# Halves for quarters: where a tile's matrix products stand between the sample steps

## The chip, the cores and the metric

The kernel runs on one core of one Trainium2 chip. The metric is the device time of one execution in microseconds (us), from the first to the last work on that core. Times of single instructions come from a profiled execution.

## What is computed

One inference step of a two-layer hybrid attention encoder, for 1,024 new frames of one stream (the prompt) and 16 new frames of each of eight running streams (the samples, 128 rows together, with 2,048 cached frames each). Cut to what matters:

```python
h = rms_norm(x, norm_w)                       # (rows, 1024), rows = 1024 prompt + 128 sample
u = h @ w_in                                  # (rows, 6144)
qd, kd, vd, gd, qs, ks, vs, gs, ga, gb = split(u)
qd, kd = rope(qd), rope(kd)
# branch "da": softmax attention, two maps per head, combined with -lam
o_da = diff_attn(qd, [cache_da_k, kd], [cache_da_v, vd], lam)
# branch "sb": stick-breaking attention
#   a = sigmoid(z) * product of sigmoid(-z) over the later keys
o_sb = sb_attn(qs, [cache_sb_k, ks], [cache_sb_v, vs])
y_da = rms_norm(o_da, subln_w) * (1 - lam_init) * silu(gd)
y_sb = o_sb * silu(gs)
x = x + (sigmoid(ga) * (y_da @ w_proj_da) + sigmoid(gb) * (y_sb @ w_proj_sb)) @ w_out
```

The prompt attends to itself (causal by chunk or by frame), the samples to their caches and their own 16 frames. All of it is in float32; the projections are computed as three matrix products of high and low halves.

## The kernel before

Each layer has two phases. `phase_mix` does the norm, the input projection and all attention; `phase_merge` does gates, projections and the residual. The change concerns `phase_mix`.

**Products.** The projection has 12 blocks of 512 columns (`NBLK`), in the order `ORDER`; in each block nine tiles of 128 rows (`NT`; the sample rows first). Tile number n = block x 9 + tile, 0 to 107. A tile is 24 matmuls of 128 x 512 into one PSUM bank (L552): eight slices of the contraction, three products each (high x high, high x low, low x high). The token `mm n p` stands for quarter p of tile n, that is six matmuls, and uses the weights of quarter p of the block. Behind a tile, `evac` empties its bank (ScalarE; for blocks 0 and 1 VectorE; for blocks 6 and 7 both, with VectorE's multiplication L918 last). The first quarter of tile n waits until tile n-2's bank is free.

**Weights.** `load_w` brings a quarter of a block's weights (512 KB) by SP's queue into one of two raw buffers, and `split` makes the high half (ScalarE, L697) and the low half (VectorE, L908) in one of five slots. The slot of a quarter is freed by the last product of an earlier block that used it. In each block the products of the first tile wait for their quarter's low half. The load two quarters on is issued when a split is done.

**Sample items.** 16 items, eight streams of branch da (items 0 to 7) and then of sb (8 to 15). An item's steps on TensorE are: `scores` (128 small matmuls, L571) and `new_scores` (L581); after the softmax or the sigmoids and the scan on ScalarE and VectorE, five rounds of `prob_t` (transposing probabilities; L590 for the 16 new keys, L594 for 512 cached keys) and `values` (L604, L611); in the end `select` (two matmuls of a small sum, L617). Between prob_t and values ScalarE copies the transposed probabilities out of PSUM; between the last values and select VectorE scales the result (L959 to L962 for da, L964 for sb). Keys and values of the caches are loaded by POOL's queue, whose waits are in order too: the loads of the next item's keys are issued behind a load of values that waits for the item before to finish its last values step. VectorE transposes the keys in place, four pieces per item (L923).

**Order.** All of this is one list, `mix_plan`. Every step has a hand-written position, in units of one tile of products; the list is sorted by position (steps of equal position keep the order in which they were added) and each engine's program is the list cut to the steps that it takes part in. So an engine's queue is in order, and a step that waits holds up what is behind it. Only TensorE takes part in `mm`. Items start at 17.9 + 3.87 s for da and then every 5.25 tiles. Tiles from 92 (`TILES_ALONE`) on are dealt out among the prompt's attention steps, by counts of quarters (`FILL`).

Of the kernel before, what the change touches and what calls it, by code (L numbers as in the profile page):

```python
# [22 lines left out]
NT = (SEQ + DEC_BATCH * DEC_SEQ) // P  # L23
# [50 lines left out]
WP = KC // 2  # L74
# [10 lines left out]
def attention_steps():  # L85

    steps, r = [], 0  # L90

    def add(*step):
        steps.append(step)

    def rounds(kind, *what):
        nonlocal r
        add(kind, *what, r)
        r += 1

    def merged(*lists):  # L100


        total = max(len(x) for x in lists)
        for k in range(total):
            for x in lists:
                for call in x[k * len(x) // total:(k + 1) * len(x) // total]:
                    call[0](*call[1:])

    def slice_in(a):
        return [(rounds, "slice_t", a, which, half) for which in range(2) for half in range(2)]  # L110

    def scores(n, m):
        add("scores", n, m)
        if n < NP_T:
            add("max", n, m)

    def values(n):
        add("values", n)
        add("out", n)

    merged(slice_in(0))
    for m in range(2):
        scores(0, m)
        add("functions", 0, m)
    for n in range(ITEMS):
        if n == NP_T - 1:
            merged(slice_in(1))
        add("weights", n)
        if n + 1 < ITEMS:
            for m in range(2):  # L130
                scores(n + 1, m)
                add("functions", n + 1, m)
        if n:
            values(n - 1)
        merged([(rounds, "prob_t", n, u, j) for u in range(1 if n < NP_T else 2) for j in range((n % NP_T + 4) // 4)])
    values(ITEMS - 1)
    return steps, r
# [8 lines left out]
def mix_plan():  # L146

    plan = []

    def at(pos, *token):  # L150
        plan.append((pos, len(plan), token))

    starts = [17.9 + 3.87 * s for s in range(DEC_BATCH)]
    starts += [starts[-1] + 3.87 + 5.25 * s for s in range(DEC_BATCH)]
    for n in range(NBLK * NT):
        for p in range(WP):
            at(n + p / WP, "mm", n, p)
        alone = n < TILES_ALONE - 1
        at(n + (1.05 if alone else 0.97), "evac", n)
        at(n + (1.30 if alone else 0.98), "store", n)  # L160
    at(0.45, "lam", 0)
    for i in range(NT):
        at(i - 2.2, "load_x", i)
        at(i - 1.9, "norm", i)
        at(i - 0.95, "ht", i)
        at(i - 0.90, "take", i)
    for n in range(NBLK * WP):
        b, p = n // WP, n % WP
        if b == 0:
            pos = -1.6 + 0.3 * p  # L170
        elif p == 0:
            pos = 0.6 if b == 1 else (b - 1) * NT + 1.6
        else:
            pos = b * NT - 1 + (p - 1) / WP + 0.26 if p < WP - 1 else b * NT + 0.3
        at(pos, "split", n)
        if n + 2 < NBLK * WP:
            at(pos + 0.02, "load_w", n + 2)
    for s, base in enumerate(starts):
        da = s < DEC_BATCH
        lag, gap = (1.4, 0.52) if da else (2.2, 0.68)  # L180
        prev = starts[s - 1] if s else 0.0
        at(prev + 0.35 if s else 2.0, "load_k", s)
        for piece in range(NPIECE):
            at(12.0 + piece if s == 0 else prev + 1.25 + piece * (base - prev - 1.9) / NPIECE, "key_t", s, piece)
        at(11.5 if s == 0 else prev - 0.5, "load_q", s)
        at(base - 0.6, "query_t", s)
        at(base, "scores", s)
        at(base + 0.05, "new_scores", s)
        at(base + 0.25, "new_take", s)
        if da:  # L190
            at(base + 0.27, "max", s)
        at(base + 0.55, "functions", s)
        if not da:
            at(base + 1.1, "scan", s)
        first = base + lag
        for r in range(PVR):
            at(first + r * gap, "prob_t", s, r)
            at(first + r * gap + 0.2, "prob_take", s, r)
            at(first + r * gap + 0.5, "values", s, r)
        end = first + (PVR - 1) * gap + 0.5  # L200
        at(end + 0.10, "scale", s)
        at(end + 0.25, "select", s)
        at(end + 0.35, "out", s)
        at(end + 0.55, "store_o", s)
        if s == 0:
            at(18.55, "load_v", 0, 1)
            at(18.56, "load_v", 0, 2)
            at(19.35, "load_vn", 0)
        at(first + gap + 0.55, "load_v", s, 3)
        at(first + 2 * gap + 0.55, "load_v", s, 4)  # L210
        if s + 1 < ITEMS_S:
            at(first + 0.55, "load_vn", s + 1)
            at(first + 3 * gap + 0.55, "load_v", s + 1, 1)
            at(first + 4 * gap + 0.55, "load_v", s + 1, 2)
    at(starts[-1] + 0.8, "prompt_first", 0)
    plan.sort()
    early = [token for pos, _, token in plan if pos < TILES_ALONE]
    late = [token for pos, _, token in plan if pos >= TILES_ALONE]
    assert all(token[0] in ("mm", "evac", "store", "split", "load_w") for token in late)
    steps, _ = attention_steps()  # L220
    for h in range(1, NC + 1):
        for step in steps:
            quarters = FILL.get(step[:4] if step[0] in ("slice_t", "prob_t") else step, 0)
            while late and (quarters or late[0][0] != "mm"):
                token = late.pop(0)
                quarters -= token[0] == "mm"
                early.append(token)
            early.append(("prompt", h, step))
    return early + late


def phase_mix(nc, l, dram, const):
    scope, sbuf, psum = open_scope(nc, l)
    HD = HEAD_DIM
    PLAN = mix_plan()
    STEPS, ROUNDS = attention_steps()
    COPIER = [r % 2 for r in range(ROUNDS)]
# [1205 lines left out]
```

## Time and profile before

| | |
|---|---|
| median of 3 runs | 2951.37 us |
| lowest, highest | 2948.59, 2952.73 us |
| profiled execution | 2951.81 us |
| its span, first to last instruction | 2950.0 us |
| granted TensorE clock, mean | 0.955 of full speed |
| TensorE matmul busy | 2669.5 us (90%) |
| VectorE busy | 1594.3 us (54%) |
| ScalarE busy | 891.8 us (30%) |

The span is what the rows below divide. In the first layer the sample items run from about 140 to 790 us, in the second from about 1614 to 2262 us. In the rows, PE is TensorE, DVE VectorE, ACT ScalarE; each matmul row gives its start, its modelled duration (matmuls are pipelined, so starts are what to subtract), the line, and in brackets the idle time of the engine before it with what ended it.

### The profile page before, as it was taken

The numbers are of one execution on the slowest core, as the hardware profiler recorded it, in microseconds if no ns is written. First come the engines' busy times: TensorE is split into PE (matmuls) and PEld (weight loads), VectorE is DVE, ScalarE is ACT, GpSimd is POOL, SyncE is SP. The second block draws the span as 40 slices with busy tenths as digits, with TensorE's granted clock in tenths as the row PEclk, the third lists the DMA queues.
The fourth block names the chain that finished last, engine by engine and source line by source line (L and its number), as shares of the span: only waits on it lengthen the run. The fifth ranks groups of instructions, "written<-read, shape, count | busy, mean of one in ns | idle before, by whom it ended". The sixth has DMA issues, their size and how long they took to land. (4 is left out here: it accounts for less than half of the span.)

```text
span 2950.0 us, 50400 instructions
## 1 busy us (share of the span) xinstructions
PE 2669.5 (90%) x21040; PEld 2038.8 (69%) x21040; DVE 1594.3 (54%) x2127; ACT 891.8 (30%) x1537; POOL 263.5 (9%) x516
## 2 busy tenths in 40 slices
PE   6988999999999899689969899999999988996998
PEld 5766777767666676568757667777676666765787
DVE  5634445545376676554356344455353766666553
ACT  3122223222354444311031222232223544443211
POOL 0011111111010011000000011111110100110000
PEclk9999999999999999789979899999999998998999
DMA  4377887867512111443244778878675121113442
GB/s 154 139 284 279 304 309 266 276 225 266 173 44 62 48 44 44 147 143 128 93 153 148 277 281 308 297 269 277 221 278 161 44 66 44 43 44 147 153 140 79
DMA packets 230842, 505.85 MB, mean 171 GB/s; under 512 B 39904, under 2 KB 110688, under 8 KB 214240
## 3 DMA queue, kind: packets, MB, share of 16 engines
q0 software_dynamic: 53248, 268.45, 25.0%
q1 hardware_dynamic: 177376, 234.28, 23.9%
q8 instruction: 163, 2.67, 0.4%
q14 instruction: 55, 0.45, 0.1%
HBM read 427.14 MB, written 75.50 MB: 170 GB/s over the span
## 5 line engine op out<-in xcount | busy, mean ns | idle before, releaser
L552 PE MATMUL A_acc<-A_w_hi,A_ht_hi 128*128 128x512 f32 x1728 | 728.2, 421 | 51.5 <-DVE A_w_lo L908 31.7
L552 PE MATMUL A_acc<-A_w_hi,A_ht_lo 128*128 128x512 f32 x1728 | 687.1, 398 | 0.0
L552 PE MATMUL A_acc<-A_w_lo,A_ht_hi 128*128 128x512 f32 x1728 | 686.3, 397 | 0.0
L552 PEld LDWEIGHTS A_acc<-A_w_hi,A_ht_hi 128*128 128x128 f32 x1728 | 332.2, 192 | 142.6 <-DVE A_w_lo L908 36.2
L552 PEld LDWEIGHTS A_acc<-A_w_hi,A_ht_lo 128*128 128x128 f32 x1728 | 331.3, 192 | 74.8
L552 PEld LDWEIGHTS A_acc<-A_w_lo,A_ht_hi 128*128 128x128 f32 x1728 | 333.2, 193 | 56.2
L923 DVE STREAM_TRANSPOSE A_kt<-A_kt 128x2048 f32<-128x2048 f32 x128 | 294.0, 2304 | 106.8 <-DMA A_kt<-in_cache_da_k 71.4
L518 PEld LDWEIGHTS A_ov<-A_kt,A_probs 128*128 128x128 f32 x1728 | 215.7, 201 | 69.8 <-issue 51.3
L518 PE MATMUL A_ov<-A_kt,A_probs 128*128 128x64 f32 (+1 forms) x1728 | 235.8, 290 | 10.1 <-issue 5.5
L497 PE MATMUL A_csc<-A_kt 64*128 64x512 f32 (+3 forms) x768 | 212.2, 542 | 25.6 <-ACT A_v L659 25.6
L908 DVE TENSOR_TENSOR A_w_lo<-A_w_raw,A_w_hi 128x1024 fp32r<-128x1024 f32 x96 | 115.9, 1214 | 169.1 <-ACT A_w_hi L697 168.8
L705 ACT ACTIVATE A_stage<-A_acc 128x512 f32<-128x512 f32 x180 | 107.5, 597 | 291.0 <-PE A_acc L552 284.1
L747 ACT ACTIVATE A_pt<-A_tr 128x512 f32<-128x512 f32 x128 | 76.3, 596 | 347.9 <-PE A_tr L594 347.9
L839 DVE TENSOR_TENSOR_SCAN A_fail<-A_kt 128x255 f32<-128x255 f32 (+7 forms) x128 | 172.4, 1347 | 0.3 <-issue 0.3
L497 PEld LDWEIGHTS A_csc<-A_kt 64*128 64x128 f32 x768 | 95.2, 193 | 103.3 <-issue 56.2
L697 ACT ACTIVATE A_w_hi<-A_w_raw 128x1024 fp32r<-128x1024 f32 x96 | 100.9, 1056 | 171.9 <-PE A_acc L552 112.3
L611 PE MATMUL A_ov<-A_v,A_pt 128*32 128x128 f32 x4096 | 138.9, 276 | 5.5 <-DMA A_v<-in_cache_da_v 5.0
L571 PE MATMUL A_csc<-A_kt,A_qkt 32*32 32x512 f32 x4096 | 142.9, 597 | 0.0
L611 PEld LDWEIGHTS A_ov<-A_v,A_pt 128*32 128x32 f32 x4096 | 104.4, 109 | 47.2 <-issue 46.8
L659 ACT ACTIVATE A_v<-A_csc,B_stats 128x256 f32<-128x256 f32 (+7 forms) x128 | 94.7, 740 | 133.7 <-DVE B_stats L813 131.2
L665 ACT ACTIVATE A_kt<-A_csc 128x256 f32<-128x256 f32 (+7 forms) x128 | 83.5, 652 | 165.9 <-DVE A_v L840 144.4
L959 DVE TENSOR_TENSOR A_cstats<-A_cstats 128x1 f32<-128x1 f32 x16 | 2.5, 159 | 219.9 <-PE A_ov L611 219.9
(138 smaller groups left out, 3466.0 us busy)
## 6 DMA issues: line engine op xcount, KB each, us to landing
A_kt<-in_cache_da_k POOLq DMA_DIRECT2D x64, 1024.0 KB, 11.0
A_v<-in_cache_da_v POOLq DMA_DIRECT2D x64, 1024.0 KB, 5.9
A_kt<-in_cache_sb_k POOLq DMA_DIRECT2D x64, 1024.0 KB, 12.3
A_v<-in_cache_sb_v POOLq DMA_DIRECT2D x64, 1024.0 KB, 6.3
A_w_raw<-in_w_in SPq DMA_DIRECT2D x96, 512.0 KB, 5.3
tmp_gates<-A_stage SPq DMA_DIRECT2D x72, 256.0 KB, 2.0
D_gate<-tmp_gates SPq DMA_DIRECT2D x72, 256.0 KB, 3.6
D_w_raw<-in_w_merge SPq DMA_DIRECT2D x32, 512.0 KB, 6.0
```

The lines of the kernel that those rows point to most:

```text
L497: last = nc.tensor.matmul(sc[:, m, c:e], qt_p[m * HD:(m + 1) * HD, qb * P:(qb + 1) * P], kt_p[m * HD:(m + 1) * HD, c:e], start=True, stop= ...
L518: last = nc.tensor.matmul(ov[:, cols], wt[:, u, j * P:(j + 1) * P], nat_v[a][:, j, cols], start=(j == 0), stop=(j == qb))
L552: last = nc.tensor.matmul(acc[:, acc_bank(n), :], h[:, k, rows], w[:, slot, cols], start=(k == 0 and j == 0), stop=(k == KC - 1 and j == 2))
L571: last = nc.tensor.matmul(csc[32 * c:32 * c + 32, b, :], qkt[quad, 0, o:o + 32], kt[quad, :, o:o + 32], start=(d == 0), stop=(d == 3))
L611: last = nc.tensor.matmul(ov[32 * c:32 * c + 32, 0:P], pt[:, slot, j, 32 * c:32 * c + 32], v_in[:, slot, j, c * P:(c + 1) * P], start=Fals ...
L659: nc.scalar.activation(e, z, ACT.Exp, scale=-1.0, bias=stats[n % 2][:, m:m + 1], accum_out=stats[n % 2][:, 2 + m:3 + m]).then_inc(S["p_s_f ...
L665: nc.scalar.activation(fun[:, m, 0:keys], z, ACT.Sigmoid).then_inc(S["p_raw_ready"], 1)
L697: nc.scalar.activation(w_hi[:, n % WSLOTS, :], w_raw[:, n % 2, :], ACT.Copy).then_inc(S["w_hi_done"], 1)
L705: ins = nc.scalar.activation(stage[:, n % 2, :], acc[:, acc_bank(n), :], ACT.Sigmoid if gate else ACT.Copy)
L839: step_(nc.vector.tensor_tensor_scan(out_, in_, in_, 1.0, ALU.mult, ALU.bypass))
L908: nc.vector.tensor_tensor(w_lo[:, n % WSLOTS, :], w_raw[:, n % 2, :], w_hi[:, n % WSLOTS, :].bitcast(F32), ALU.subtract).then_inc(S["w_lo_ ...
L923: nc.vector.transpose(keys, keys).then_inc(S["key_turned"], 1)
```

## The change

In the plan, a tile's quarters stood at n, n + 0.25, n + 0.5 and n + 0.75. From tile 18 on (the third block) quarters 0 and 1 now both stand at n, and quarters 2 and 3 both at n + 0.5. The first two blocks keep quarters. Nothing else is edited.

```diff
--- before.py
+++ after.py
@@ -154,7 +154,7 @@
     starts += [starts[-1] + 3.87 + 5.25 * s for s in range(DEC_BATCH)]
     for n in range(NBLK * NT):
         for p in range(WP):
-            at(n + p / WP, "mm", n, p)
+            at(n + (p // 2) / 2 if n >= 2 * NT else n + p / WP, "mm", n, p)
         alone = n < TILES_ALONE - 1
         at(n + (1.05 if alone else 0.97), "evac", n)
         at(n + (1.30 if alone else 0.98), "store", n)
```

## Rows read from the trace of the kernel before

**Rows 1.** Busy time by stretch: sum, PE, PEld, DVE, ACT, POOL, clock, DMA.
```profile
300.00:400.00 100.00, 97.73 (x1197) 73.04 (x1181) 48.72 (x45) 27.02 (x46) 12.05 (x23) 1.00 0.81 301
```

**Rows 2.** Waits of PE: us in total, times, longest us.
```profile
PE A_acc L552 <- DVE A_w_lo L908: 31.7, 11, 7.0
```

**Rows 3.** Timeline of PE, item 9's last values and select: start, us.
```profile
529.14 0.39 PE L552 MATMUL A_acc<-A_w_hi,A_ht_lo 128*128 128x512 f32 x1
529.46 1.08 PE L611 MATMUL A_ov<-A_v,A_pt 128*32 128x128 f32 x32
530.47 0.50 PE L552 MATMUL A_acc<-A_w_hi,A_ht_hi 128*128 128x512 f32 x1
530.81 0.40 PE L552 MATMUL A_acc<-A_w_lo,A_ht_hi 128*128 128x512 f32 x1
...
531.73 0.40 PE L552 MATMUL A_acc<-A_w_hi,A_ht_lo 128*128 128x512 f32 x1
532.06 0.43 PE L617 MATMUL A_ov<-A_osc,pair_sum 128*64 128x128 f32 x2
532.42 0.50 PE L552 MATMUL A_acc<-A_w_hi,A_ht_hi 128*128 128x512 f32 x1
532.76 0.39 PE L552 MATMUL A_acc<-A_w_lo,A_ht_hi 128*128 128x512 f32 x1
```

**Rows 4.** Timeline of PE: products around a prob_t alone (item 9).
```profile
521.07 0.39 PE L552 MATMUL A_acc<-A_w_hi,A_ht_lo 128*128 128x512 f32 x1
...
521.97 0.39 PE L552 MATMUL A_acc<-A_w_lo,A_ht_hi 128*128 128x512 f32 x1
```

**Rows 5.** Timeline of PE: products around values and prob_t together (item 4).
```profile
320.87 0.39 PE L552 MATMUL A_acc<-A_w_hi,A_ht_lo 128*128 128x512 f32 x1
...
322.93 0.40 PE L552 MATMUL A_acc<-A_w_lo,A_ht_hi 128*128 128x512 f32 x1
```

**Rows 6.** Timeline of PE: products around an item's first values and next prob_t.
```profile
544.81 0.40 PE L552 MATMUL A_acc<-A_w_hi,A_ht_lo 128*128 128x512 f32 x1
...
546.22 0.39 PE L552 MATMUL A_acc<-A_w_lo,A_ht_hi 128*128 128x512 f32 x1
```

**Rows 7.** Timeline of DVE beside items 9 and 10.
```profile
530.61 0.29 DVE L964 TENSOR_TENSOR A_osc<-A_ov,own 128x128 f32<-128x128 f32 x1 [2.42 <-PE A_ov L611]
...
540.60 2.31 DVE L923 STREAM_TRANSPOSE A_kt<-A_kt 128x2048 f32<-128x2048 f32 x1 [0.40 <-DMA A_kt<-in_cache_sb_k]
542.83 0.65 DVE L918 TENSOR_TENSOR A_stage<-A_acc,A_stage 128x512 f32<-128x512 f32 x1
```

**Rows 8.** Timeline of POOL: the loads of the next keys.
```profile
531.61 2.97 POOL L767 DMA_DIRECT2D A_kt<-in_cache_sb_k  x4
```

**Rows 9.** Timeline of PE: the first product of tile 62.
```profile
543.58 0.47 PE L552 MATMUL A_acc<-A_w_hi,A_ht_hi 128*128 128x512 f32 x1
```

**Rows 10.** Timeline of PE and DVE: products (45,1) and (45,3), and VectorE between.
```profile
409.07 0.50 PE L552 MATMUL A_acc<-A_w_hi,A_ht_hi 128*128 128x512 f32 x1
...
409.80 0.35 DVE L962 TENSOR_SCALAR A_osc<-A_ov,A_cstats 128x128 f32<-128x128 f32 x1
...
412.71 1.22 DVE L908 TENSOR_TENSOR A_w_lo<-A_w_raw,A_w_hi 128x1024 fp32r<-128x1024 f32 x1
...
413.98 0.50 PE L552 MATMUL A_acc<-A_w_hi,A_ht_hi 128*128 128x512 f32 x1 [1.31 <-DVE A_w_lo L908]
```

**Rows 11.** Timeline of PE: first products of (27,3), (70,1), (72,1), (72,3).
```profile
248.38 0.79 PE L552 MATMUL A_acc<-A_w_hi,A_ht_hi 128*128 128x512 f32 x1 [7.04 <-DVE A_w_lo L908]
...
617.94 0.50 PE L552 MATMUL A_acc<-A_w_hi,A_ht_hi 128*128 128x512 f32 x1
...
631.39 0.50 PE L552 MATMUL A_acc<-A_w_hi,A_ht_hi 128*128 128x512 f32 x1 [1.57 <-DVE A_w_lo L908]
...
639.49 0.80 PE L552 MATMUL A_acc<-A_w_hi,A_ht_hi 128*128 128x512 f32 x1 [4.15 <-DVE A_w_lo L908]
```

**Rows 12.** Busy time behind a wait before (67,0); columns as rows 1.
```profile
586.50:590.50 4.00, 4.00 (x11) 3.14 (x12) 4.00 (x3) 0.00 (x0) 0.00 (x0) 0.57 1.00 379
```

## The prediction

> **What bounds the kernel now.** I read the windows first. In the stretch of mix where the sample items run, TensorE is busy for 97.73 of 100 us at a granted clock of 1.00 and no other engine passes half [rows 1]; the second layer repeats the first. So here the time is TensorE's own queue: what it executes, plus the moments in which its head waits. The table of waits then says what those moments are: over both layers products waited 31.7 us for the low halves of the weights, eleven times [rows 2]. The third view is TensorE's timeline, which prices a break in the run of products. (n,p) below is quarter p of tile n; "first start" is the start of its first matmul.
>
> **What the change is, in queues.** Only TensorE's loop acts on "mm" tokens. Quarters 1 and 3 of tiles 18 to 91 move a quarter of a tile forward past any sample step between; the order on VectorE, ScalarE, SP and POOL stays, DMA issues included. Tiles 92 to 107 are dealt out by the counted fills: one weight split slides behind one quarter inside the same fill, and no order against a prompt step changes. Sorting the plan by its positions gives 146 runs of products between sample steps in tiles 18 to 91 before, 117 after. Of the 29 breaks that go, 13 join a values step to the prob_t behind it, 9 join other steps (5 values behind new_scores, 4 scores behind prob_t), and 7 put a select right behind the last values of its item (items 2, 5, 6, and 9, 11, 13, 15). Between prob_t and its values there are two quarters in both orders.
>
> **Breaks that go.** Products follow each other at 0.23 us, so a quarter is 6 x 0.23 = 1.38 us. From the last product before a break to the second after it, less 0.46, a values step costs 1.21 us (529.14 to 530.81) and a select 0.57 (531.73 to 532.76) [rows 3]; a prob_t costs 0.44 (521.07 to 521.97) [rows 4]; values and prob_t together 1.60 (320.87 to 322.93) [rows 5]. Joining the two saves 0.05. For the nine others the trace of one row does not decide: entry is 0.32 instead of 0.23 and exit 0.34 instead of 0.23 [rows 3], so a break is worth 0.05 to 0.20; I take 0.20, since the steps joined are both long. Sum: 13 x 0.05 + 9 x 0.20 = 2.4 us gained per layer, bounds 1.1 (22 x 0.05) and 4.4 (22 x 0.20).
>
> **Selects left without cover.** The select waits for VectorE's scaling of ov, which waits for the values. Today one quarter of 1.38 us stands between and hides it; seven times per layer nothing will. Sb items: the product behind the values starts at 530.47, the scaling runs 530.61 to 530.90 [rows 3, 7]. A select could start at about 530.95 and the next product 0.36 later (532.06 to 532.42), at 531.31: 0.84 after 530.47, where a covered select costs 0.57. Loss 0.27, four times: 1.1 us. Da items have four VectorE steps: the product starts at 409.07, the last scaling ends at 410.15 [rows 10], the select at 410.2, the next product at 410.57: 1.50 instead of 0.57. Loss 0.93, three times: 2.8 us. Behind the select nothing of another engine waits longer than that. Below this it could only be cheaper if VectorE answered faster than these rows; it was idle before the scaling at 530.61 for 2.42 us, so they are the fast case.
>
> **Products that arrive at a late weight or a late bank.** These waits end at a time set by VectorE and loads, whose chain starts when an item's last values are done (POOL holds the next keys' loads behind a values wait: they issue at 531.61, right after [rows 8]). What TensorE used to do between that start and the wait, and now does before or after, is lost. Per layer:
> (27,3) waited 7.04 until 248.38 [rows 11]. The values and prob_t that stood ahead of it move behind it; such a pair costs 0.95 (544.81 to 546.22) [rows 6]. Loss 0.95.
> (45,3) waited 1.31 until 413.98, for the split at 412.71 behind the scaling and maximum of the items [rows 10]. (45,1), 1.38 us, moves ahead of the chain's start. Loss 1.38, of which 0.93 is booked above as the select of item 6: 0.45.
> (62,0) needs the bank that VectorE empties at 542.83 to 543.48, behind a key transpose that waits for its DMA [rows 7]. It started at 543.58 without a wait [rows 9]; the bank was free 13.0 us after 530.47. Now (59,3) goes ahead of the values, and behind them stand the select (0.84) and eight quarters (11.0), 11.9 with nothing for the small prob_t of item 10. It waits 1.1.
> (72,1) waited 1.57 until 631.39 and (72,3) 4.15 until 639.49, that is 13.45 and 21.55 after the product behind item 11's values at 617.94 [rows 11]. Now (70,1), 1.38 us, goes ahead of those values and a 0.95 pair goes behind (72,3). Loss 2.33, of which 0.27 is booked: 2.06. The wait at (72,1) grows to about 3 us, since the select and seven quarters fill 0.84 + 9.7 of its 13.45.
> Sum 0.95 + 0.45 + 1.1 + 2.06 = 4.6 us. The other waits of products in these tiles keep the same work between start and end, and stay. Where a first prob_t of an item has one quarter less to cover the functions and the scan (items 3, 7, 9, 11, 13, 15), TensorE waits for nothing today; I book nothing, and each such place could cost at most its quarter, 1.38.
>
> **Clock.** After waits of some microseconds the granted clock drops: from 586.50, behind a wait of 2.55 us, it averages 0.57 over 4 us [rows 12], where 1.00 is the 2.4 GHz level and 0.50 the 1.2 GHz one. A new drop of that kind costs about 2 us. The one new wait of that size, at (72,1), has the fixed end of (72,3)'s wait behind it, which takes the drop in; I book nothing, and up to three drops per layer for the upper bound (three selects behind a whole scores, new_scores and values run).
>
> **Sum.** Per layer -2.4 + 1.1 + 2.8 + 4.6 = +6.1; two layers 12.2. The profiled execution took 2951.81 us, so 2964.0; it lies 0.4 above the median of the runs, which is nothing here. About 0.2% (5.9 us) is what a measurement of this kernel can tell from no change.
>
> **Rivals.** (1) The loads do not end those waits at fixed times, because they come forward with TensorE: the 4.6 vanishes and +1.5 per layer stays: 2955. For it: (62,0) has no wait today. Against: the keys' loads issue within about 1.2 us of the values' end [rows 3, 8], and the transpose behind them was waiting for data.
> (2) Faster: a break costs more than its rows, because short runs of products hold the granted clock down and longer ones would free it. It decides where 29 breaks return more than the 8.5 us of waits, that is above 0.29 us each, and is measurable above 0.40; at 0.60 the sum is 2 x (8.5 - 17.4) = -18, so 2934. Against: the clock is 1.00 with runs of six and twelve products in rows 1, and the drops I see follow waits. The Trainium skill, page "TensorE: Matmul & The Clock Gate", section "A second HAM failure mode: psum-queue depth-cycling", says that micro-idles between groups of matmuls can make the clock swing and cost throughput; that would speak for this change, and the granted clock of 1.00 across such breaks disagrees with it here.
> (3) Slower still: the longer sample stretches and waits drop the clock three more times per layer, 2 us each: 2976. For it: 0.57 behind 2.55 us of waiting. Against: most new waits are near 1 us.
>
> **How the numbers follow.** Forecast 0.55, rival 1 0.20, rival 2 0.08, rival 3 0.17. The forecast's own range is 2958 to 2970. With the bounds (break savings 4.4 and no growth at loads: 2951; smallest savings and three drops per layer: 2979) I give 2951 to 2978. Faster: rival 2, 0.08. Same (2946 to 2957.7): rival 1 and a little of the forecast, 0.21. Slower 0.71.
>
> **What would show it.** Right: select rows of items 2, 5, 6, 9, 11, 13, 15 directly behind values, with TensorE idle on VectorE's L962 or L964, some 0.4 and 1.1 us each; a wait of about 1.1 us before (62,0) on L918; the waits of products on L908 up from 31.7 to about 40 us (per layer 0.95 at (27,3), 0.7 at (45,3), 1.4 at (72,1), 1.1 at (72,3)); values and prob_t adjacent at 1.60. Wrong: fewer than half of those waits, a first start of (72,1) less than 13 us after item 11's last values, or a granted clock in the sample stretches that differs from before by more than 0.01.

## The result, and the profile after

The kernel with halves took 2959.68 us (median of 6 runs, 2956.45 to 2970.64), the kernel before 2950.58 us beside it (6 runs, 2948.59 to 2953.82). The ratio is 1.0038, with a 95% interval of 1.0024 to 1.0052: slower, by 11.2 us (7.1 to 15.3) of 2950.6 if one goes by the ratio, by 9.1 if one goes by the medians. The forecast was +12.2 us, 2964.0, with a range of 2951 to 2978. The profiled execution took 2957.32 us, its span 2955.5, which is 5.5 more than the profiled one before.

**Same bound.** The windows of the kernel after, over the stretch of [rows 1] and then over the two whole stretches in which sample items run. Columns as in [rows 1].

```profile
300.00:400.00 100.00, 97.28 (x1183) 72.61 (x1182) 47.57 (x44) 26.01 (x46) 12.12 (x23) 1.00 0.80 298
...
140.00:800.00 660.00, 617.28 (x6842) 462.34 (x6840) 298.27 (x240) 171.35 (x265) 79.48 (x124) 0.97 0.74 265
1614.00:2262.00 648.00, 608.69 (x6778) 456.07 (x6778) 296.64 (x235) 170.13 (x262) 79.48 (x124) 0.98 0.75 268
```

The two long windows of the kernel before:

```profile
140.00:800.00 660.00, 624.63 (x6860) 464.37 (x6859) 300.49 (x247) 175.06 (x270) 79.19 (x124) 0.98 0.75 266
1614.00:2262.00 648.00, 614.45 (x6803) 456.66 (x6772) 294.16 (x234) 170.78 (x261) 79.18 (x124) 0.97 0.75 268
```

TensorE is still the full engine (97.28 of 100 us) and still at 1.00. Over the long stretches the granted clock is 0.97 and 0.98; before it was 0.98 and 0.97. So in these two profiles the clock has not changed much, and what is left to look at is TensorE's waits. The table of waits of the kernel after, TensorE's rows for products, values and selects (line waited for: us in total, times, longest):

```profile
PE A_acc L552 <- DVE A_w_lo L908: 39.7, 12, 7.5
PE A_ov L604 <- DMA A_v_new<-out_v_da: 23.8, 2, 12.4
...
PE A_acc L552 <- DVE A_stage L918: 8.2, 6, 2.9
...
PE A_ov L617 <- DVE A_osc L962: 6.3, 6, 1.1
...
PE A_ov L617 <- DVE A_osc L964: 3.3, 8, 0.4
...
PE A_ov L611 <- DMA A_v<-in_cache_da_v: 3.2, 4, 1.4
```

The first row answers to [rows 2]: 31.7 has become 39.7. The L918 row of the kernel before:

```profile
PE A_acc L552 <- DVE A_stage L918: 6.6, 4, 2.6
```

The two L617 rows are new: selects waited for nothing before, and now fourteen of them wait, six of branch da at 1.1 us and eight of branch sb at 0.4 us. The two rows that name a DMA went the other way, from 26.3 and 5.0.

**A select without its cover.** TensorE's and VectorE's timelines of the kernel after: item 9's last values and select, as in [rows 3, 7], then item 5's, of branch da.

```profile
531.96 0.39 PE L552 MATMUL A_acc<-A_w_hi,A_ht_lo 128*128 128x512 f32 x1
532.28 1.08 PE L611 MATMUL A_ov<-A_v,A_pt 128*32 128x128 f32 x32
533.77 0.43 PE L617 MATMUL A_ov<-A_osc,pair_sum 128*64 128x128 f32 x2 [0.41 <-DVE A_osc L964]
534.14 0.50 PE L552 MATMUL A_acc<-A_w_hi,A_ht_hi 128*128 128x512 f32 x1
534.47 0.40 PE L552 MATMUL A_acc<-A_w_lo,A_ht_hi 128*128 128x512 f32 x1
...
533.43 0.29 DVE L964 TENSOR_TENSOR A_osc<-A_ov,own 128x128 f32<-128x128 f32 x1 [3.77 <-PE A_ov L611]
...
375.57 1.08 PE L611 MATMUL A_ov<-A_v,A_pt 128*32 128x128 f32 x32
377.71 0.43 PE L617 MATMUL A_ov<-A_osc,pair_sum 128*64 128x128 f32 x2 [1.06 <-DVE A_osc L962]
378.07 0.50 PE L552 MATMUL A_acc<-A_w_hi,A_ht_hi 128*128 128x512 f32 x1
```

In [rows 3] six products stood between the values and the select. Now the select follows the values at once, and TensorE stands still while VectorE scales. From the last product to the second one behind, less 0.46, item 9 costs 534.47 - 531.96 - 0.46 = 2.05 us where values and select apart cost 1.21 + 0.57. Item 5 stands idle for 1.06 us.

**Products that arrive at the same late event.** TensorE's waits at first products in the first layer of the kernel after, and the VectorE and POOL rows behind the one at 546.90 (compare [rows 7 to 11]).

```profile
246.75 0.79 PE L552 MATMUL A_acc<-A_w_hi,A_ht_hi 128*128 128x512 f32 x1 [7.51 <-DVE A_w_lo L908]
...
416.92 0.50 PE L552 MATMUL A_acc<-A_w_hi,A_ht_hi 128*128 128x512 f32 x1 [1.74 <-DVE A_w_lo L908]
...
546.90 0.50 PE L552 MATMUL A_acc<-A_w_hi,A_ht_hi 128*128 128x512 f32 x1 [1.48 <-DVE A_stage L918]
...
589.75 0.72 PE L552 MATMUL A_acc<-A_w_hi,A_ht_hi 128*128 128x512 f32 x1 [2.90 <-DVE A_stage L918]
...
621.45 1.08 PE L611 MATMUL A_ov<-A_v,A_pt 128*32 128x128 f32 x32
...
635.62 0.50 PE L552 MATMUL A_acc<-A_w_hi,A_ht_hi 128*128 128x512 f32 x1 [2.50 <-DVE A_w_lo L908]
...
643.89 0.80 PE L552 MATMUL A_acc<-A_w_hi,A_ht_hi 128*128 128x512 f32 x1 [5.12 <-DVE A_w_lo L908]
...
534.43 2.98 POOL L767 DMA_DIRECT2D A_kt<-in_cache_sb_k  x4
...
543.95 2.31 DVE L923 STREAM_TRANSPOSE A_kt<-A_kt 128x2048 f32<-128x2048 f32 x1 [2.12 <-DMA A_kt<-in_cache_sb_k]
546.19 0.65 DVE L918 TENSOR_TENSOR A_stage<-A_acc,A_stage 128x512 f32<-128x512 f32 x1
```

Read the last three from the top: the keys' loads issue behind item 9's values (534.43), the transpose of those keys waits 2.12 us for them, and the multiplication that empties the bank is queued behind the transpose. From VectorE's scaling to that transpose it is 543.95 - 533.43 = 10.5 us, and it was 540.60 - 530.61 = 10.0 before [rows 7]: the event comes at a nearly fixed distance behind the values, and it does not come forward with TensorE. (62,0), which waited for nothing [rows 9], waits 1.48 us. The same holds at item 11. A product could follow its last values about 1.01 us behind their start (530.47 - 529.46 in [rows 3]); from there to (72,1) it is 635.62 - 621.45 - 1.01 = 13.2 us, and it was 13.45 before [rows 11].

**What a join gives back.** TensorE's timeline of the kernel after at three kinds of joins, of each the last product ahead and the second product behind: scores, new_scores and values; values with prob_t; prob_t with scores and new_scores.

```profile
336.43 0.39 PE L552 MATMUL A_acc<-A_w_hi,A_ht_lo 128*128 128x512 f32 x1
...
342.74 0.39 PE L552 MATMUL A_acc<-A_w_lo,A_ht_hi 128*128 128x512 f32 x1
...
361.95 0.39 PE L552 MATMUL A_acc<-A_w_hi,A_ht_lo 128*128 128x512 f32 x1
...
364.00 0.40 PE L552 MATMUL A_acc<-A_w_lo,A_ht_hi 128*128 128x512 f32 x1
...
523.93 0.39 PE L552 MATMUL A_acc<-A_w_hi,A_ht_lo 128*128 128x512 f32 x1
...
529.67 0.39 PE L552 MATMUL A_acc<-A_w_lo,A_ht_hi 128*128 128x512 f32 x1
```

Scores and new_scores alone, in the timeline of the kernel before:

```profile
480.24 0.40 PE L552 MATMUL A_acc<-A_w_hi,A_ht_lo 128*128 128x512 f32 x1
...
485.55 0.40 PE L552 MATMUL A_acc<-A_w_lo,A_ht_hi 128*128 128x512 f32 x1
```

Less 0.46, scores and new_scores alone take 4.85 us. With values joined they take 5.85, against 4.85 + 1.21 = 6.06 apart: 0.21 back. With a prob_t ahead (0.44, [rows 4]) they take 5.28, against 5.29: nothing back. Values with prob_t take 1.59, where [rows 5] gave 1.60.

### The profile page after: what moved, and what is told of

Same layout as the page of the kernel before. It is cut to its first block and busy times, and to the rows that moved or that the text cites. A ratio compares the mean times of both kernels' runs of the same rounds, so it can differ in the third digit from the quotient of the medians.

```text
span 2955.5 us, 50400 instructions
## 1 busy us (share of the span) xinstructions
PE 2666.6 (90%) x21040; PEld 2043.4 (69%) x21040; DVE 1594.6 (54%) x2127; ACT 890.5 (30%) x1537; POOL 264.6 (9%) x516
## 3 DMA queue, kind: packets, MB, share of 16 engines
q0 software_dynamic: 53248, 268.45, 24.8%
## 5 line engine op out<-in xcount | busy, mean ns | idle before, releaser
L552 PE MATMUL A_acc<-A_w_hi,A_ht_hi 128*128 128x512 f32 x1728 | 719.7, 416 | 62.0 <-DVE A_w_lo L908 39.7
L908 DVE TENSOR_TENSOR A_w_lo<-A_w_raw,A_w_hi 128x1024 fp32r<-128x1024 f32 x96 | 116.1, 1215 | 175.0 <-ACT A_w_hi L697 174.6
## 6 DMA issues: line engine op xcount, KB each, us to landing
A_kt<-in_cache_da_k POOLq DMA_DIRECT2D x64, 1024.0 KB, 10.5
```

Source lines behind the costliest of these rows:

```text
L552: last = nc.tensor.matmul(acc[:, acc_bank(n), :], h[:, k, rows], w[:, slot, cols], start=(k == 0 and j == 0), stop=(k == KC - 1 and j == 2))
L908: nc.vector.tensor_tensor(w_lo[:, n % WSLOTS, :], w_raw[:, n % 2, :], w_hi[:, n % WSLOTS, :].bitcast(F32), ALU.subtract).then_inc(S["w_lo_ ...
```

## The experiments

Runs of one group share their runs of the kernel before, whose medians were 2949.66 us (23 runs, 2943.81 to 2957.12), 2952.74 (24, 2943.14 to 2957.60) and, for the last one, 2951.0 (11). "By the ratio" is (ratio - 1) x 2950.

**The change again**, in a group with the next three. No edit.

> The changed kernel once more, as the yardstick of this group. Waits account (bare selects 3.9 us per layer, late products about 3, joins -1.7): +5.5 to +7 us in a run whose clock behaves as in the profile. Clock account (some runs take extra stretches at half clock): a wide spread again, about 2956 to 2971, with a lower mean granted clock in the longer runs and a median some 9 us above the kernel before.

2960.89 us (6 runs, 2958.06 to 2970.82), ratio 1.0042 (1.0026 to 1.0059): +12.4 us by the ratio. The first measurement holds. Every run lies above the +5.5 to +7 us of the waits account. The spread is the one that the clock account expected, and the two longest runs have the lowest granted clock (0.950; the mean of the six is 0.952, that of the 23 runs of the kernel before 0.954). So this run alone does not decide between the two accounts; the next three do. Its waits of products:

```profile
PE A_acc L552 <- DVE A_w_lo L908: 37.7, 12, 7.3
...
PE A_acc L552 <- DVE A_stage L918: 7.3, 6, 2.7
```

In the first profile of this kernel they were 39.7 and 8.2. Two profiles of one kernel differ by 2.9 us here, and sums of such waits are no more exact than that.

**The seven covers put back.** The tiles whose quarter stood between an item's last values and its select keep quarters; all others have halves. Against the changed kernel:

```diff
-            at(n + (p // 2) / 2 if n >= 2 * NT else n + p / WP, "mm", n, p)
+            at(n + (p // 2) / 2 if n >= 2 * NT and n not in (29, 41, 45, 59, 70, 80, 91) else n + p / WP, "mm", n, p)
```

> Halves, but quarters in the seven tiles 29, 41, 45, 59, 70, 80, 91, so that every select has its quarter in front again. Waits account: the 3.9 us of bare selects per layer go, and with them the longer waits before (45,3), (62,0) and most of (72,1); what stays are the joins (-1.7) and the pairs moved behind (27,3) and (72,3) (+0.5 to +0.95 each): within 2 us of the kernel before. Clock account: nine of ten joins are still there, so still about +9 us with a wide spread.

2949.43 us (11 runs), ratio 0.9997 (0.9987 to 1.0007). Seven tiles of 74 return the whole loss, 11 us, while 20 of the 29 breaks per layer stay joined. Its waits of products and selects:

```profile
PE A_acc L552 <- DVE A_w_lo L908: 36.5, 12, 7.4
...
PE A_acc L552 <- DVE A_stage L918: 4.1, 4, 2.3
```

No L617 row is left, and L918 is back below its value before. L908 keeps 4.8 us of its growth. Some 3.6 us of that lie at tiles 27 and 72. Another 1.3 us lie at (45,3) in the second layer, where the profile of the kernel before shows no wait, though it has one in the first layer [rows 10]; what that profile did there is told further down.

**Those two tiles as well** (27 and 72 added to the list above).

> As the one before, with quarters in tiles 27 and 72 too, so that the pairs stand ahead of (27,3) and (72,3) again. Waits account: only the joins stay, -1.7 us per layer, so about 3 us faster than the kernel before, at the edge of what can be measured. Clock account: as slow as the full change, about +9 us.

2949.19 us (11 runs), ratio 0.9995 (0.9985 to 1.0005). Some 3 us below the kernel before were expected. L908 fell to 33.8, but the time did not follow by an amount that can be told from nothing; by the waits it should have been 2.7 us less than the run above, and the intervals are 3 us wide on either side.

**Only the seven tiles in halves**, everything else as before.

```diff
-            at(n + p / WP, "mm", n, p)
+            at(n + (p // 2) / 2 if n in (29, 41, 45, 59, 70, 80, 91) else n + p / WP, "mm", n, p)
```

> Quarters as before, and halves in the seven tiles 29, 41, 45, 59, 70, 80, 91 alone: seven bare selects per layer and hardly a join (137 runs of products, not 146). Waits account: selects 3.9, (45,3) 0.4, (62,0) 1.1 to 1.5, (72,1) and (72,3) about 1.1, joins -0.5, together +6 per layer and +12 us: at least as slow as the full change. Clock account, in which the joined stretches of sample steps are what costs: close to the kernel before, within 4 us.

2965.39 us (5 runs), ratio 1.0053 (1.0038 to 1.0068): +15.6 us. The seven tiles alone cost at least as much as the whole change. L617 waits 6.3 and 3.3 as after the change, L908 35.9, L918 7.5. With this the clock account, in which the joined steps are what costs, falls as the cause: it expected some +9 us of the two kernels that keep most joins (nothing came), and less than 4 of this one, which has hardly any (15.6 came).

**Every select bare, no product moved.** On the kernel before:

```diff
-        at(end + 0.25, "select", s)
+        at(end + 0.001, "select", s)
```

> Products in quarters as in the kernel before; only the position of each select is moved, so that all 16 stand right behind their item's last values and the quarter that hid VectorE's scaling comes after. No product moves ahead of any values. Waits account: 8 da selects x 0.93 and 8 sb selects x 0.27, 9.6 us per layer, less what later fixed waits take in (items 1, 6, 8, 10, 11: about 2.7) and less 0.2 for joins: +6 to +7 per layer, +12 to +14 us. If the price of the seven tiles lay in the products moved ahead of the values instead, this kernel would stay within 3 us of the kernel before.

2963.91 us (6 runs), ratio 1.0043 (1.0028 to 1.0058): +12.7 us, with the products in quarters. Its waits:

```profile
PE A_ov L617 <- DVE A_osc L962: 16.9, 16, 1.1
...
PE A_ov L617 <- DVE A_osc L964: 6.6, 16, 0.4
```

All 32 selects wait, each for the 1.1 or 0.4 us that the changed kernel shows at fourteen. At 0.28 and 0.93 us apiece they should cost 16 x 0.28 + 16 x 0.93 = 19.4; the waits of products for VectorE fell by 3.9 (L908 to 30.2, L918 to 4.2), which leaves 15.5, inside the interval (8.3 to 17.1).

**Selects later instead.** The change kept, and the select with what follows it moved back by a third of a tile, so that products stand ahead of it again:

```diff
-        at(end + 0.25, "select", s)
-        at(end + 0.35, "out", s)
-        at(end + 0.55, "store_o", s)
+        at(end + 0.60, "select", s)
+        at(end + 0.70, "out", s)
+        at(end + 0.90, "store_o", s)
```

> Halves as in the full change, with select, out and store of an item 0.35 of a tile later, so that a half always stands between the last values and the select. The products moved ahead of the values stay moved. Waits account: the selects' 3.9 us per layer go, but behind the item 6, 9 and 11 values TensorE still arrives early at (45,3), (62,0) and (72,1), (72,3): 1.4 to 1.9, 1.4 and 2.3, with 0.5 at (27,3) and -1.7 for joins: +4 per layer, +7 to +9 us. If bare selects were the whole of it: about -3 us.

2959.89 us (12 runs), ratio 1.0030 (1.0020 to 1.0039): +8.9 us. The bare selects are gone, no L617 row is left, and some three quarters of the loss stay:

```profile
PE A_acc L552 <- DVE A_w_lo L908: 36.5, 12, 7.8
...
PE A_acc L552 <- DVE A_stage L918: 11.5, 8, 2.4
```

L908 is up by 4.8 against before and L918 by 4.9. So late products are enough by themselves to keep the kernel slower. Part of them are this edit's own: L918 is at 8.2 after the change alone, and (45,3) waits 3.25 us in both layers here, where the change alone has 1.74 and 1.76. The run shows that late products cost; how much the change's own cost, it does not show.

**The keys' loads ahead of the values wait.** If the late products wait for keys that POOL issues too late, an earlier issue must shorten those waits. For items 9 to 15 the keys' loads go ahead of a load of values that waits for the last values of an earlier item (the keys of item 11 stood behind the wait for item 9 [rows 7, 8]); first on the changed kernel, then on the kernel before.

```diff
-        at(prev + 0.35 if s else 2.0, "load_k", s)
+        at((prev + 0.1 if s > 8 else prev + 0.35) if s else 2.0, "load_k", s)
```

> Halves as in the full change; for sb items POOL issues the next keys' loads before the load that waits for the last values, so that their chain starts at the scores (2 to 5 us earlier). Waits account: the waits before (57,0), (62,0), (67,0) on the bank and before (72,1) on the weights shrink to what VectorE's scan leaves, 5 to 6 us per layer less, and what hangs behind (72,3) moves with them: 8 to 14 us faster than the full change, 2947 to 2953. If the loads' issue does not set those waits (VectorE's own queue does, or the loads only land as fast as the values' loads let them): no change against the full change, about 2960.

> The kernel before with the same edit of POOL's order alone. Waits account: (57,0), (67,0), (72,1) lose 0.8, 2.5 and 1.4 us per layer with the half-clock stretch behind the second; 4 to 6 per layer, so 2939 to 2943. If loads of keys and values only trade places on the DMA engines: within 3 us of the kernel before, or slower by new waits of values steps on their loads.

With halves 2945.71 us (12 runs), ratio 0.9982 (0.9971 to 0.9993). With quarters 2940.36 us (7 runs, 2936.83 to 2942.50), ratio 0.9965 (0.9952 to 0.9977): faster than the kernel before by 10.3 us. That is what was expected with quarters. With halves 8 to 14 us against the change alone were expected; by the ratios (1.0038 or 1.0042 to 0.9982) it is some 17. TensorE's timeline of the kernel before at (67,0):

```profile
586.50 0.50 PE L552 MATMUL A_acc<-A_w_hi,A_ht_hi 128*128 128x512 f32 x1 [2.55 <-DVE A_stage L918]
```

POOL's timeline of the kernel with quarters and keys first, and TensorE's at (67,0) and (72,3):

```profile
528.32 2.98 POOL L767 DMA_DIRECT2D A_kt<-in_cache_sb_k  x4 [7.02 <-PE A_csc L571]
531.28 0.75 POOL L779 DMA_DIRECT2D A_v<-in_cache_sb_v  x1
...
585.35 0.50 PE L552 MATMUL A_acc<-A_w_hi,A_ht_hi 128*128 128x512 f32 x1 [1.25 <-DVE A_stage L918]
...
634.56 0.50 PE L552 MATMUL A_acc<-A_w_hi,A_ht_hi 128*128 128x512 f32 x1 [2.39 <-DVE A_w_lo L908]
```

The loads now wait only for the scores that free the keys' buffer (528.32, where [rows 8] has 531.61), and the waits at (67,0) and (72,3) fall from 2.55 and 4.15 to 1.25 and 2.39. With halves the same two fall from 2.90 and 5.12 to 1.38 and 3.46, and (62,0) waits for nothing. These waits hang on POOL's queue. The other outcome, loads of values that come later in exchange, did not show: TensorE's waits for them are 24.3 and 3.0 with quarters, 26.3 and 5.0 before.

**Best of both**: the covers put back and the keys first.

> Halves everywhere from tile 18 on except in seven tiles that cover a select (29, 41, 45, 59, 70, 80, 91), and POOL's order with the next item's key loads ahead of the load that waits for the last values. Theory A (order costs are the bare selects and the late products, joins of steps are worth almost nothing): the same as the quarters with the keys first, 2937 to 2943 us. Theory B (joins worth 0.05 to 0.20 us each, 40 of them over two layers): 3 to 5 us below that kernel, 2934 to 2937. Theory C (breaks cost more through the clock): below 2930.

2939.04 us (6 runs, 2932.31 to 2947.20), ratio 0.9952 (0.9938 to 0.9966). The interval overlaps that of quarters with keys first. A break that costs far more than its rows (the third theory) is out. The median lies where the first theory put it, but joins worth nothing and joins worth 0.05 to 0.20 us each are too close for these six runs to tell apart.

## Why the prediction was right

Forecast and measurement agree: +12.2 us against +11.2 (7.1 to 15.3) and, in the repeat, +12.4. The mechanism is the one that was forecast: selects that lose their cover, and products that arrive early at events that do not come forward. The sizes of two terms were less exact, and their errors go against each other. Term by term, for both layers, in us:

| term | forecast | first profile after | profile of the repeat |
|---|---|---|---|
| breaks joined | -4.8 | -3.4 | -3.4 |
| sb selects bare | +2.2 | +2.2 (8 x 0.28) | +2.2 |
| da selects bare | +5.6 | +5.6 (6 x 0.93) | +5.6 |
| late products | +9.2 | +9.6 (L908 +8.0, L918 +1.6) | +6.7 (L908 +6.0, L918 +0.7) |
| sum | +12.2 | +14.0 | +11.1 |

**Breaks.** The 13 joins of values with prob_t gave 0.05 each, as forecast. The nine others were the one choice that no row decided: 0.20 was taken. The five with values behind new_scores gave 0.21, the four with scores behind prob_t 0.01 or less. So 13 x 0.05 + 5 x 0.21 + 4 x 0.01 = 1.7 per layer instead of 2.4. This term was mis-sized, by a little.

**Bare selects.** Values with a bare select take 2.05 us in sb; apart, over all rows of the profile before, the two take 1.206 and 0.562 in the median. That is 0.28 more (0.27 was said). Items 5 and 6 of da measured 0.93 and 0.92 more than their steps with a covered select (0.93). This step is shown from two sides: it appears with selects moved and products left alone, and goes with the seven quarters put back.

**Late products.** Right in kind, less so one by one. (27,3) grew by 0.47 and 0.45 in the two layers, not 0.95: from (27,1) to the end of that wait it is 10.99 and 10.59 us before, 10.65 and 10.25 after, so the end came forward by 0.34. (62,0) got 1.48 and 1.46 where 1.1 was said. (72,1) grew by 0.93 and 1.81, (72,3) by 0.97 and 0.88. (45,3) grew by 0.43 in the first layer (0.45 was said) and by 1.76 in the second. Some 1.3 of that 1.76 is not the change's: in the profile before, the product came late there by itself, behind 1.39 us of idle time at a new_scores (1882.61) and a stretch of low clock, and had nothing left to wait for. (67,0), which was not in the sum, changed by +0.35 and -1.05, and (57,0) by -0.32 and -0.36.

The total on L908 was forecast at about 40 and is 39.7 in one profile, 37.7 in the other. The forecast contradicts itself here: its list of signs has 4.15 us per layer on L908, which gives 40, while the terms that entered its sum are 0.95 + 0.45 + 2.06 = 3.46, which gives 38.6. Without the 1.3 us above, the late products are 8.3 us in the first profile and 5.4 in the repeat. The run times lie between: +11.2, less 7.8 for the selects and with 3.4 for the joins given back, leaves 6.8. So 9.2 was rather too much, as was the 4.8 for the breaks, and that the sum came within 1 us is in part luck.

**Why the profiled pair shows 5.5 and not 14.** Three things outside the change differ between the two profiled executions. Waits for loads of values were 4.3 us shorter after (2.5 and 1.8, above); the larger, at item 0 of both layers, came to between 23.4 and 24.8 us in every profile of the experiments, with quarters as with halves, and the 26.3 of before stands alone. Idle time at new_scores that no release in the profile explains was 1.9 us before, 1.39 of it at 1882.61, and 0.6 after. And the second layer of the execution before had two stretches at a lower clock which the one after did not. Windows of the kernel before:

```profile
1883.00:1887.00 4.00, 4.00 (x41) 2.48 (x29) 3.01 (x5) 0.97 (x2) 2.86 (x5) 0.64 0.37 108
...
2060.45:2064.45 4.00, 4.00 (x12) 3.09 (x12) 4.00 (x3) 0.00 (x0) 0.00 (x0) 0.64 0.99 377
```

Each is 4 x (1 - 0.64) = 1.4 us of clock. 14.0 - 4.3 - 1.3 - 2.9 = 5.5, as measured, but not quite where it was measured. From the first scores of item 0 to the first transposition for the prompt (L473), the stretches that the change touches, the pair differs by 4.05 us in the first layer and by -0.30 in the second, together 3.75; the other 1.8 us lie outside. So some 2 us of this account stay unexplained. The same two stretches take 1304.5 us together in the profile before, 1296.6 and 1290.8 in those of the two kernels with covers back, which lose nothing; 1308.2 and 1306.9 in the two profiles of the changed kernel, 1314.7 with the seven tiles alone, 1309.8 with every select bare and 1303.8 with the selects later, which all lose time. Every kernel that loses time is 7 us or more above both kernels with covers back, so the loss lies in these stretches; the profile before is a long one of its kind. The medians over runs, which average such things, are the ones to compare the sum with.

**The rivals.** (1) Loads that come forward with TensorE: falls, by the 10.5 and 13.2 us that stay nearly fixed behind the values (10.0 and 13.45 before), and by the kernels with keys first, in which an earlier issue shortens those same waits. (2) Breaks that cost more through the clock: falls. With 20 joins per layer kept and the seven covers back, the time is that of before, 0.9997 (0.9987 to 1.0007), where 40 joins at the 0.29 us from which this rival decides would have given back 11.6 us. The Trainium skill, page "TensorE: Matmul & The Clock Gate", section "A second HAM failure mode: psum-queue depth-cycling", tells of a kernel in which micro-idles between groups of matmuls made the clock swing and cost throughput. Read as a rule, that would have longer runs of products pay off; no run here shows it, and the granted clock from 300 to 400 us is 1.00 in quarters and in halves. (3) More clock drops: falls as the cause. The granted clock of the two sample stretches is 0.97 and 0.98 after, 0.98 and 0.97 before. Over the whole execution the runs of the repeat have less clock than those of the kernel before (0.9522 against 0.9539 in the mean), so a small share is not excluded. But clock and loss do not go together: the two kernels with covers back have 0.9528 and 0.9525 and lose no time, the seven tiles alone have 0.9532 and lose 15.6 us, and the kernel with every select bare has 0.9532, its runs of the kernel before 0.9531, and loses 12.7.

**What stays open.** The waits and the joins of single kernels add up to differences of 1 to 3 us that no group of runs here resolved: the kernel before alone spreads over 14 us in 24 runs. Why the covers put back return all 11 us although 4.8 us of waits on L908 remain is accounted for (L918 is 2.5 below its value before, and 20 joins return up to 3.4), but not shown. Nor is it shown why the runs of the changed kernel have a little less clock over the whole execution.

## What to carry to other kernels

A piece of work that looks like filler between two steps may be the cover of a wait on another engine: before pieces are merged, list for every step that waits how much work stands ahead of it, and keep that piece. Moving work past a wait that ends at a fixed time, set by a load or another engine, costs up to the work's whole length wherever the engine then stands idle. And where such a wait shows, look first at what issues the load: here one token moved in the issuing queue was worth more than any order of the products that was tried.

## What the hardware showed that was not expected

The price of a break in a run of matmuls depends on which steps meet. A prob_t joined to 128 small score matmuls gives 0.01 us back, values joined to new_scores 0.21.

The length of a wait does not by itself say whether the clock falls behind it. Windows of 4 us of the kernel after, from the end of a wait of 2.90 us, of 2.50 us and of 1.38 us:

```profile
589.75:593.75 4.00, 4.00 (x11) 3.13 (x12) 4.00 (x3) 0.00 (x0) 0.00 (x0) 0.57 0.90 342
...
635.62:639.62 4.00, 3.16 (x13) 2.18 (x13) 3.88 (x3) 0.27 (x1) 0.00 (x0) 1.00 1.02 388
...
2061.38:2065.38 4.00, 4.00 (x25) 3.01 (x26) 4.00 (x3) 0.00 (x0) 0.00 (x0) 1.00 1.02 384
```

Behind 2.50 us it stays at 1.00, while before the change 2.43 us at 2060.45 was followed by 0.64, and so was, ahead of 1883.00, an idle time of 1.39 us at a new_scores that ended at 1882.61. The same windows at (67,0) and (72,3) of the kernel with quarters and keys first, behind 1.25 and 2.39 us:

```profile
585.35:589.35 4.00, 4.00 (x25) 3.01 (x26) 4.00 (x3) 0.00 (x0) 0.00 (x0) 1.00 0.66 251
634.56:638.56 4.00, 4.00 (x45) 2.99 (x45) 2.88 (x2) 1.54 (x2) 0.00 (x0) 1.00 0.59 208
```

The kernel before has 0.57 behind its wait at (67,0) [rows 12] and 0.50 behind the one at (72,3):

```profile
639.49:643.49 4.00, 4.00 (x9) 3.15 (x10) 2.17 (x1) 1.03 (x2) 0.00 (x0) 0.50 0.47 143
```

So part of the gain of keys first is clock: over those 4 us, 4 x 0.43 = 1.7 us and 4 x 0.50 = 2.0 us in the first layer.
